# Projection of a hybrid decoder layer by seven of eight half products, keys normed in one operation per tile

## The chip, the cores and the metric

The kernel runs on one core of one Trainium2 chip. Its time is the device time of one execution in microseconds (us). The engines are TensorE (PE, its weight loads PEld), VectorE (DVE), ScalarE (ACT), GpSimd (POOL) and SyncE (SP, which issues DMAs); each runs its own instructions in order and waits for others by semaphores.

## The reference

Two layers over 512 prompt tokens and 8 decode tokens, all float32, D = 1024:

```python
h = x + W_out [ SB(xn) | RET(xn) | NSA(xn) ]      # xn = RMSNorm(x)
y = h + W_down relu(RMSNorm(h) W_up)^2

(sb_q, sb_k, sb_v, r_q, r_k, r_v, r_g, n_q, c_k, c_v, s_k, s_v, w_k, w_v,
 n_g) = jnp.split(xn @ w_in, cuts, axis=-1)          # w_in: 1024 x 3096
nsa_qk = lambda a, g: rope(rms_norm(hd(a), g), pos, 16, ROPE_THETA)   # 8 query heads
'n_q': nsa_qk(n_q, q_norm_g), 'c_k': nsa_qk(c_k, k_norm_g[0]),         # 3 kinds of keys,
's_k': nsa_qk(s_k, k_norm_g[1]), 'w_k': nsa_qk(w_k, k_norm_g[2])       # 2 heads each
'r_q': rope(r_q), 'r_k': rope(r_k) * HEAD_DIM ** -0.5, 'n_g': sigmoid(n_g)
```

Three attentions (stick-breaking, retention, sparse) follow, then the output product and the MLP. The decode tokens also read paged caches; the compressed cache (keys and values of 8 sequences, 16 items) is weighted, summed and mapped while the projection runs.

## The kernel before, in words

A loop over two layers runs four blocks: `project`, `stick_breaking_and_retention`, `sparse_attention`, `mix_and_mlp`. Each block ends with all engines meeting. The change touches `project` (lines 461 to 809), `cmp_buffer` (L292) and the constant `CMP_BUFS`.

`project` holds the normed tokens feature-major in `xt` (8 blocks k of 128 features by 520 tokens, split into two halves of 260 columns). The weights come in six chunks of 512 columns, in the order of `CHUNKS`, through a ring of three slots; SP loads the next chunk into a slot when `freed` says so (L272). There are 24 units, one per output tile of 128 columns. A unit is 16 products (L551: 8 blocks k times 2 halves, 128x128 weights against 260 columns) into two of the eight PSUM banks. ScalarE copies the tile to SBUF (L645), TensorE turns it back to token-major by 5 transposes (L537, `turn_back`), and ScalarE copies that into `big` (L632, `take_back`), the array `proj`. TensorE does unit u before it turns back unit u - 1. Every float32 product is two records of the trace.

Beside this: ScalarE, VectorE and TensorE norm the tokens first (L638 to L710). VectorE then waits for the 33 small loads (`small_ready`, L833) before it makes the row numbers (L720 to L724) by which GpSimd gathers the cache items (L301) into four buffers. GpSimd weights an item (L791), VectorE sums it over 8 (L730), TensorE pools two items after each of units 6 to 13 (L560), and L565 and L568 map them. After unit 11 (`TAIL`) the 24 gate columns follow (L576 to L584). VectorE squares and sums the query and key heads (L738 to L740), takes the roots, norms and turns the queries of five token tiles (L751 to L756, with the helper `rope`, L454 to L459), computes the gates by reciprocals (L761 to L765), and at last turns the retention heads and multiplies them by the decay (L775). GpSimd norms and turns the keys, tile by tile and kind by kind (L803, L804, `rope`, L809). After unit 19 TensorE turns queries and keys of all five tiles feature-major in one go (L526, copied by L609 and L612), after unit 23 the retention heads.

The MLP and the output product of `mix_and_mlp` already go by seven of eight half products: for a pair of output tiles, the blocks k are taken in pairs (LO and HI, even and odd), and four sums of weight blocks (L2279 to L2284) and four sums of the moving data let 28 products of 4 groups each, into bank 0 and bank 2 (L2042, L2052, L2072, L2078, L2106, L2112, L2116), stand for 32. In between ScalarE takes snapshots of bank 0 (L2210) and VectorE combines them with the other banks (L2304, L2336, L2338, L2365).

## Time and profile before

| | |
|---|---|
| time, median of 3 runs | 1883.16 us (1882.98 to 1883.17) |
| the profiled execution, its own time | 1886.09 us |
| its span in the trace | 1884.3 us |
| mean granted TensorE clock | 0.940 |
| TensorE busy | 1735.2 us (92%) |
| VectorE, ScalarE, GpSimd busy | 896.1, 517.0, 551.5 us |
| L551, the products of the projection | 349.1 us busy |

The projection blocks run from 28.5 to 229.4 us and from 953.8 to 1154.5 us of the span. A row of a timeline gives start, duration, engine, line and operation, what it writes and reads, how often in a row, and in brackets the idle time of the engine before it and what ended it.

### The profile page before, as it was taken

The page shows a single profiled execution, that of the slowest core. Times are in us where ns is not written, and L with a number is a line of the kernel's source. Part 1 is how long each engine was busy: PE and PEld are TensorE (multiplying, and loading weights), DVE is VectorE, ACT ScalarE, POOL GpSimd, SP SyncE. Part 2 cuts the span into 40 slices and gives each one's busy share as a digit, 9 for nine tenths or more (in the row PEclk, how much of TensorE's full clock was granted, in tenths as well). Part 3 has the DMA queues.
Part 4 walks back from the last instruction along what each step waited for, and adds up shares of the span by engine and source line. Part 5 has one row for each costly group of instructions (what it writes and reads, how often), then busy time and mean ns, then how long its engine had stood idle before and what let it go on. Part 6 is the DMA issues. An engine that isn't in the chain of part 4 may idle for free. (4 is left out here: it accounts for less than half of the span.)

```text
span 1884.3 us, 24981 instructions
## 1 busy us (share of the span) xinstructions
PE 1735.2 (92%) x9202; PEld 1391.0 (74%) x9202; DVE 896.1 (48%) x1721; ACT 517.0 (27%) x1309; POOL 551.5 (29%) x750
## 2 busy tenths in 40 slices
PE   5999877778989999999989998787889899999998
PEld 5888754445678888888878887444548788888887
DVE  4258355853454433344324655568435444444333
ACT  2122343446422201111111223355562221111102
POOL 0466201622122222222317461037112222121313
PEclk8999967889899999999999998788899999999999
DMA  6651041536322222222246213036281122222223
GB/s 214 227 176 45 1 126 68 185 117 233 104 89 90 84 72 75 83 90 90 90 155 226 92 43 102 24 124 234 92 254 48 57 79 89 90 90 89 90 90 135
DMA packets 107961, 210.25 MB, mean 112 GB/s; under 512 B 28160, under 2 KB 37168, under 8 KB 103360
## 3 DMA queue, kind: packets, MB, share of 16 engines
q1 hardware_dynamic: 92976, 141.52, 22.8%
q0 software_dynamic: 13824, 67.12, 10.3%
q8 instruction: 76, 1.25, 0.3%
q14 instruction: 45, 0.37, 0.1%
q10 hardware_dynamic: 1040, 0.00, 0.0%
HBM read 199.93 MB, written 17.06 MB: 115 GB/s over the span
## 5 line engine op out<-in xcount | busy, mean ns | idle before, releaser
L551 PE MATMUL ps<-xt,ring 128*128 128x260 f32 x1536 | 349.1, 386 | 8.8 <-DVE xt L710 8.8
L551 PEld LDWEIGHTS ps<-xt,ring 128*128 128x128 f32 x1536 | 290.8, 192 | 54.2 <-issue 9.9
L2210 ACT ACTIVATE tt<-ps 128x260 f32<-128x260 f32 x108 | 41.8, 387 | 354.8 <-PE ps L2106 236.1
L2210 ACT ACTIVATE scr<-ps 128x260 f32<-128x260 f32 x108 | 41.8, 387 | 354.6 <-PE ps L2106 228.9
L645 ACT ACTIVATE tt<-ps 128x520 f32<-128x520 f32 x48 | 29.0, 604 | 313.4 <-PE ps L551 313.4
L730 DVE TENSOR_REDUCE big<-tt 128x128 f32<-128x1024 f32 x32 | 61.3, 1943 | 108.9 <-POOL tt L791 54.5
L1372 PEld LDWEIGHTS ps<-cst,xt 128*128 128x128 f32 x328 | 38.9, 153 | 81.2 <-ACT xt L1435 52.2
L1513 DVE TENSOR_REDUCE small<-ps 128x1 f32<-128x512 f32 (+3 forms) x128 | 56.7, 485 | 86.6 <-PE ps L1357 86.1
L1372 PE MATMUL ps<-cst,xt 128*128 128x128 f32 x328 | 66.2, 316 | 33.6 <-ACT xt L1435 24.9
L2152 POOL TENSOR_TENSOR x_fm<-x_fm,scr 128x260 f32<-128x260 f32 x60 | 50.7, 845 | 157.8 <-DVE scr L2365 54.5
L2152 POOL TENSOR_TENSOR x_fm<-x_fm,tt 128x260 f32<-128x260 f32 x58 | 48.0, 827 | 164.3 <-DVE tt L2365 71.2
L2052 PE MATMUL ps<-big,ring 128*128 128x260 f32 x384 | 92.3, 382 | 0.0
L2042 PE MATMUL ps<-big,ring 128*128 128x260 f32 x384 | 92.3, 382 | 0.0
L2072 PE MATMUL ps<-big,ring 128*128 128x260 f32 x384 | 92.0, 382 | 0.0
L1425 ACT ACTIVATE xt<-ps,small 128x512 f32<-128x512 f32 (+3 forms) x128 | 67.2, 525 | 69.9 <-DVE small L1513 69.8
L2072 PEld LDWEIGHTS ps<-big,ring 128*128 128x128 f32 x384 | 73.0, 190 | 11.2
L2042 PEld LDWEIGHTS ps<-big,ring 128*128 128x128 f32 x384 | 73.0, 190 | 11.2
L2052 PEld LDWEIGHTS ps<-big,ring 128*128 128x128 f32 x384 | 72.9, 190 | 11.3
L1435 ACT ACTIVATE xt<-xt,small 128x512 f32<-128x512 f32 (+3 forms) x128 | 64.9, 557 | 34.1 <-DVE small L1498 34.1
L1925 POOL TENSOR_TENSOR tt<-ring,tt 128x1024 f32<-128x1024 f32 (+1 forms) x32 | 58.1, 1820 | 50.9 <-DVE scr L1759 37.8
L287 POOL DMA_INDIRECT ring<-in_cache_sb_k,row_i x16 | 15.7, 979 | 152.3 <-POOLq L901 136.5
L2178 POOL TENSOR_TENSOR big<-big 128x260 f32<-128x260 f32 x16 | 11.8, 737 | 161.0 <-ACT big L2215 161.0
(431 smaller groups left out, 3580.4 us busy)
## 6 DMA issues: line engine op xcount, KB each, us to landing
ring<-in_w_up SPq DMA_DIRECT2D x16, 2048.0 KB, 8.4
ring<-in_w_down SPq DMA_DIRECT2D x16, 2048.0 KB, 7.9
ring<-in_w_in SPq DMA_DIRECT2D x15, 2048.0 KB, 10.2
ring<-in_state_win_k SPq DMA_DIRECT2D x2, 2048.0 KB, 8.2
ring<-in_state_win_v SPq DMA_DIRECT2D x2, 2048.0 KB, 9.9
ring<-in_w_out SPq DMA_DIRECT2D x4, 1024.0 KB, 6.4
ring<-in_w_out SPq DMA_DIRECT2D x8, 512.0 KB, 9.0
out_s_win_k<-in_state_win_k SPq DMA_DIRECT2D x2, 2044.0 KB
```

The lines of the kernel that those rows point to most:

```text
L551: ins = pe.matmul(self.ps[:, 2 * (u % 2) + half, 0:H], w[:, k, f * P:(f + 1) * P], self.xtv[:, k, half * H:(half + 1) * H], start=(k == 0) ...
L730: dve.tensor_reduce(c_sum[i % 2], self.cmp_buffer(i).rearrange("p (i n) -> p n i", i=8), AXX, ALU.add).then_inc(c_summed, 1)
L1372: ins = pe.transpose(turn_bank(g)[:, b * P:(b + 1) * P], prob[slot(w, g)][:, b * P:(b + 1) * P], self.c("ident"))
L1425: act.activation(pr[:, 0:nk], bank(u, g)[:, 0:nk], ACT.Exp, bias=nmax[slot(u, g)], accum_out=rsum[:, slot(u, g):slot(u, g) + 1]).then_inc( ...
L1435: act.activation(pr, pr, ACT.Copy, scale=rcp[:, k:k + 1]).then_inc(normed, 1)
L1513: dve.tensor_reduce(nmax[slot(u, g)], bank(u, g)[:, 0:(qt + 1) * P], AXX, ALU.max, negate=True).then_inc(nmax_ready, 1)
L1925: pool.tensor_tensor(prod[half][:, 0:n * 256].rearrange("p (i n) -> p i n", i=n), self.slot(IT_K + b)[:, half * 1024:half * 1024 + n * 256 ...
L2042: ins = pe.matmul(bank(u, 0), w[:, lo(k), 0, :], mv[:, lo(k), h0], start=(k == 0), stop=True, skip_group_check=True)
L2052: ins = pe.matmul(bank(u, 1), w[:, hi(k), 0, :], mv[:, hi(k), h0], start=(k == 0), stop=True, skip_group_check=True)
L2072: ins = pe.matmul(bank(u, 0), w[:, hi(k), 1, :], tv[:, 3, k, :], start=False, stop=True, skip_group_check=True)
L2152: pool.tensor_tensor(x, x, t, ALU.add).then_inc(done, 1)
L2210: act.activation(tmp(u, j), bank(u, 0), ACT.Copy).then_inc(done, 1)
```

## The change

Units 0 and 1 are computed as before. The other 22 become 11 pairs p = 1 to 11. Each takes 28 products in seven groups of four, and its last two groups (`p4_p3`) run after the first two of the next pair. VectorE makes four sums of the tokens once per layer and four weight sums per pair (into unused parts of `proj`), and the combinations. Slot 0 to 2 are freed by the last products and sums that read them. The turns of queries and keys are spread over pairs 10 and 11, three blocks at a time through one bank; the cache items are summed in batches inside pairs 3 to 7 and pooled in pairs 4 to 8; their buffers become three. The squares of the heads move to ScalarE, in pair 8, roots and the first three query tiles to pair 9, the rest to pairs 10 and 11. The gates are computed on ScalarE as exp(-log(1 + exp(-x))), and GpSimd multiplies them and the decay in. On GpSimd the three kinds of keys of a tile are one operation each.

```diff
-CMP_BUFS = 4
+CMP_BUFS = 3
...
+        C_ITEMS, MAP_AT = 2 * NB, 9
+        sums_at = {3: (0, 3), 4: (3, 6), 5: (6, 9), 6: (9, 12), 7: (12, 16)}
+        pool_at = {4: (0, 2, 3), 5: (3, 5, 6), 6: (6, 8, 9), 7: (9, 11, 12), 8: (12, 14, 16)}
+        TAIL_AT, SQUARES_AT, NORM_AT, GATES_AT, QK_TURNS = 2, 8, 9, 10, (10, 11)
...
+        bank = lambda p, x: self.ps[:, 4 * (p % 2) + x, 0:H]
+        sample_bank = lambda u: self.ps[0:NB, 4 * ((u // 2 + 1) % 2) + 1, 264:264 + P]
-            self.freed[c] = ((mm_done, 4 * (c + 1)),) if c + SLOTS <= IT_KW else ()
-
-        fm = lambda u: self.tt[:, units[u][1] if units[u][0] == 0 else u % 2, :]
+            self.freed[c] = ((m_f, 2 * c + 1), (s_ready, 4 * (2 * c + 1))) if c + SLOTS <= IT_KW else ()
...
+                def turn_qk():
+                    pe.wait_ge(c_map_copied, 2)
+                    if n_turns >= 1:
+                        pe.wait_ge(t_copied, n_turns)
+                    pe.wait_ge(q_ready, t + 1)
+                    if second:
+                        pe.wait_ge(k_ready, t + 1)
...
                 def turn_back(u):
...
+                    p, x = divmod(u, 2)
+                    if p == 0:
+                        pe.wait_ge(plain_copied, 2)
+                    elif x == 0:
+                        pe.wait_ge(e11, p)
+                        pe.wait_ge(e12, p)
+                    else:
+                        pe.wait_ge(e21, p)
+                        pe.wait_ge(e22, p)
                     if u >= 1:
                         pe.wait_ge(out_ready, u)
+                    if p + 1 < NP:
+                        pe.wait_ge(e11, p + 1)
...
+                def p4_p3(p):
+                    w = weights(p)
+                    pe.wait_ge(n_3, p)
+                    for k in range(4):
+                        ins = pe.matmul(bank(p, 0), w[:, hi(k), 1, :], x_sum[3][:, k, :], start=False, stop=True,
+                                        skip_group_check=True)
+                    ins.then_inc(m_f, 1)
+                    pe.wait_ge(e22, p)
+                    pe.wait_ge(s_ready, 4 * p)
+                    for k in range(4):
+                        ins = pe.matmul(bank(p, 2), w_sum[3][:, k, :], self.xtv[:, hi(k), h1], start=False, stop=True,
+                                        skip_group_check=True)
+                    ins.then_inc(m_g, 1)
+
...
+                for p in range(1, NP):
+                    if p % 2 == 0:
+                        self.wait_item(pe, p // 2)
+                    if p == 2:
+                        pe.wait_ge(plain_copied, 2)
+                    if p >= 3:
+                        pe.wait_ge(e21, p - 2)
+                        pe.wait_ge(e11, p - 2)
+                    p1(p)
+                    if p in QK_TURNS:
+                        turn_qk()
+                    p2(p)
+                    if p in QK_TURNS:
+                        turn_qk()
+                    if p == TAIL_AT + 1:
+                        pe.wait_ge(tail_read, 1)
+                        pe.transpose(self.ps[:, 7, 384:512], tail_fm, ident).then_inc(tail_mm, 1)
...
+                    if p >= 2:
+                        p4_p3(p - 1)
+                    if p in QK_TURNS:
+                        turn_qk()
+                    if p in pool_at:
+                        pool_keys(*pool_at[p][0:2])
+                    pe.wait_ge(n_1, p)
+                    pe.wait_ge(s_ready, 4 * p - 1)
...
+                    for k in range(4):
+                        ins = pe.matmul(bank(p, 0), w_sum[1][:, k, :], x_sum[1][:, k, :], start=False, stop=True,
+                                        skip_group_check=True)
+                    ins.then_inc(m_c, 1)
+                    if p >= 3:
+                        pe.wait_ge(e12, p - 2)
+                    for k in range(4):
+                        pe.matmul(bank(p, 2), w_sum[0][:, k, :], x_sum[0][:, k, :], start=(k == 0), stop=True,
                                   skip_group_check=True)
+                    turn_back(2 * p - 2)
...
+                    if p in QK_TURNS:
+                        turn_qk()
+                    pe.wait_ge(n_2, p)
+                    for k in range(4):
+                        ins = pe.matmul(bank(p, 0), w_sum[2][:, k, :], x_sum[2][:, k, :], start=False, stop=True,
+                                        skip_group_check=True)
+                    ins.then_inc(m_e, 1)
+                    turn_back(2 * p - 1)
+                    if p in QK_TURNS:
+                        turn_qk()
+                    if p in pool_at:
+                        pool_keys(*pool_at[p][1:3])
...
@@ ScalarE @@
+                def snap(p, summed, u, h, done):
+                    act.wait_ge(summed, p)
+                    act.activation(fm(u)[:, h], bank(p, 0), ACT.Copy, scale=q_scale(p)).then_inc(done, 1)
+
+                def head_squares(t):
+                    n = rows(t)
+                    if t >= 2:
+                        act.wait_ge(sq_summed, t - 1)
+                    act.activation(sq_q[t % 2][0:n], pj[0:n, t, N_Q:N_Q + 512].rearrange("p (h d) -> p h d", d=HD), ACT.Square)
+                    act.activation(sq_k[t % 2][0:n].rearrange("p (c g) d -> p c g d", c=3), kview(t, n), ACT.Square
+                                   ).then_inc(sq_made, 1)
...
@@ VectorE @@
+                def sums_123(p):
+                    w = weights(p)
+                    if p == 1 or p % 2 == 0:
+                        self.wait_item(dve, p // 2)
+                    if p >= 2:
+                        dve.wait_ge(m_e, p - 1)
+                    dve.tensor_tensor(w_sum[0], w[:, LO, 1, :], w[:, HI, 1, :], ALU.add).then_inc(s_ready, 1)
+                    dve.tensor_tensor(w_sum[2], w[:, LO, 0, :], w[:, LO, 1, :], ALU.subtract).then_inc(s_ready, 1)
+                    dve.wait_ge(s_ready, 4 * p - 3)
+                    dve.tensor_tensor(w_sum[1], w_sum[0], w[:, LO, 0, :], ALU.subtract).then_inc(s_ready, 1)
+
+                def sum_4(p):
+                    if p >= 2:
+                        dve.wait_ge(m_g, p - 1)
+                    dve.wait_ge(s_ready, 4 * p - 1)
+                    dve.tensor_tensor(w_sum[3], weights(p)[:, HI, 0, :], w_sum[1], ALU.subtract).then_inc(s_ready, 1)
+
...
+                def sum_items(first, last):
+                    for i in range(first, last):
+                        dve.wait_ge(c_weighted, i + 1)
+                        if i >= 8:
+                            dve.wait_ge(c_pooled, i - 7)
+                        dve.tensor_reduce(c_sum[i % 8], self.cmp_buffer(i).rearrange("p (i n) -> p n i", i=8), AXX, ALU.add
+                                          ).then_inc(c_summed, 1)
+
+                def head_sums():
+                    for t in range(TILES):
+                        n = rows(t)
+                        dve.wait_ge(sq_made, t + 1)
+                        dve.tensor_reduce(msv[0:n, t, 0:8], sq_q[t % 2][0:n], AXX, ALU.add)
+                        dve.tensor_reduce(msv[0:n, t, 8:14], sq_k[t % 2][0:n], AXX, ALU.add).then_inc(sq_summed, 1)
+                    dve.wait_ge(sq_summed, TILES)
+                    dve.tensor_scalar(ms, ms, 1.0 / HD, EPS, ALU.mult, ALU.add).then_inc(var_ready, 1)
+
...
+                def queries(t):
...
+                    dve.tensor_copy(tq[0][0:n, 0:1], tq[1][0:n, 0:1]).then_inc(q_ready, 1)
...
+                sums_123(1)
...
+                for p in range(1, NP + 1):
+                    if p < NP:
+                        dve.wait_ge(m_b, p)
+                        dve.wait_ge(n_1, p)
+                        combine(p, 2 * p, h0, 1, e11)
+                    if p >= 2:
+                        dve.wait_ge(m_g, p - 1)
+                        combine(p - 1, 2 * p - 2, h1, 2, e12)
+                    if p < NP:
+                        sum_4(p)
+                    if p == 1:
+                        dve.tensor_copy(self.ident_b[:], self.c("ident"))
+                        dve.tensor_copy(self.sb_neg_b[:], stage[:, 0:128])
+                        dve.tensor_copy(self.nsa_neg_b[:], stage[:, 128:256])
+                        dve.tensor_copy(self.cmp_neg_b[:], stage[:, 256:320])
+                    if p in sums_at:
+                        sum_items(*sums_at[p])
+                    if p == SQUARES_AT:
+                        head_sums()
+                    if p == NORM_AT:
+                        head_roots()
+                        for t in range(3):
+                            queries(t)
+                    if p == 10:
+                        for t in range(3, TILES):
+                            queries(t)
+                        for t in range(2):
+                            ret_rope(t)
+                    if p == 11:
+                        for t in range(2, TILES):
+                            ret_rope(t)
+                    if p < NP:
+                        dve.wait_ge(m_e, p)
+                        dve.wait_ge(n_3, p)
+                        combine(p, 2 * p + 1, h1, 2, e22)
+                    if p + 1 < NP:
+                        sums_123(p + 1)
@@ GpSimd @@
-                    for j in range(3):
-                        kk = kview(t, n)[:, j]
-                        r = rsv[0:n, t, 8 + 2 * j:10 + 2 * j].unsqueeze(2).broadcast_to([n, 2, HD])
-                        link(pool.tensor_tensor(kk, kk, r, ALU.mult))
-                        link(pool.tensor_tensor(kk, kk, self.gk[0:n, j].unsqueeze(1).broadcast_to([n, 2, HD]),
-                                                ALU.mult))
-                        self.rope(pool, link, kk, 8, cosn[0:n, t, :].unsqueeze(1).broadcast_to([n, 2, 8]),
-                                  sinn[0:n, t, :].unsqueeze(1).broadcast_to([n, 2, 8]),
-                                  [z[0:n, 0:16].rearrange("p (g d) -> p g d", g=2) for z in tk], [n, 2])
+                    kk = kview(t, n)
+                    r = rsv[0:n, t, 8:14].rearrange("p (c g) -> p c g", c=3).unsqueeze(3).broadcast_to([n, 3, 2, HD])
+                    link(pool.tensor_tensor(kk, kk, r, ALU.mult))
+                    link(pool.tensor_tensor(kk, kk, self.gk[0:n].unsqueeze(2).broadcast_to([n, 3, 2, HD]), ALU.mult))
+                    self.rope(pool, link, kk, 8, cosn[0:n, t, :].unsqueeze(1).unsqueeze(1).broadcast_to([n, 3, 2, 8]),
+                              sinn[0:n, t, :].unsqueeze(1).unsqueeze(1).broadcast_to([n, 3, 2, 8]),
+                              [z[0:n].rearrange("p (c g d) -> p c g d", c=3, g=2) for z in tk], [n, 3, 2])
                     pool.tensor_copy(tk[0][0:n, 0:1], tk[1][0:n, 0:1]).then_inc(k_ready, 1)
+                for t in range(TILES):
+                    n = rows(t)
+                    pool.wait_ge(roped, t + 1)
+                    x = pj[0:n, t, R_Q:R_V].rearrange("p (h d) -> p h d", d=HD)
+                    pool.tensor_tensor(x, x, dec[0:n, t, :].unsqueeze(2).broadcast_to([n, 8, HD]), ALU.mult
+                                       ).then_inc(ret_ready, 1)
+                for n, tiles, made in ((P, slice(0, 4), 3), (NB, slice(4, 5), 4)):
+                    pool.wait_ge(gate_made, made)
+                    x = pj[0:n, tiles, R_G:R_G + 256]
+                    pool.tensor_tensor(x, x, e_rg[0:n, tiles, :], ALU.mult)
```

## Rows read from the trace of the kernel before

**Rows 1.** The page, part 1: busy time, share of the span, instructions.
```profile
PE 1735.2 (92%) x9202; PEld 1391.0 (74%) x9202; DVE 896.1 (48%) x1721; ACT 517.0 (27%) x1309; POOL 551.5 (29%) x750
```
**Rows 2.** The windows: busy us (and count) per engine, granted clock, DMA share, GB/s.
```profile
80.00:120.00 40.00, 40.00 (x207) 34.98 (x206) 21.36 (x12) 6.45 (x15) 36.35 (x23) 1.00 0.59 200
...
237.50:255.00 17.50, 14.98 (x51) 11.57 (x51) 15.81 (x25) 6.20 (x5) 0.00 (x0) 0.50 1.09 288
188.00:194.30 6.30, 3.87 (x33) 3.02 (x31) 0.00 (x0) 4.39 (x12) 4.92 (x22) 1.00 0.00 0
```
**Rows 3.** The timeline of TensorE in the projection of the first layer.
```profile
67.19 0.71 PE L537 MATMUL ps<-cst,tt 128*128 128x128 f32 x5
67.73 7.18 PE L551 MATMUL ps<-xt,ring 128*128 128x260 f32 x32
...
75.29 7.18 PE L551 MATMUL ps<-xt,ring 128*128 128x260 f32 x32
...
188.05 0.82 PE L526 MATMUL ps<-cst,big 128*128 128x128 f32 x6
...
194.30 7.28 PE L551 MATMUL ps<-xt,ring 128*128 128x260 f32 x32
...
223.22 0.71 PE L537 MATMUL ps<-cst,tt 128*128 128x128 f32 x5
...
229.39 0.61 PE L906 MATMUL ps<-sb_neg_b,ident_b 128*128 128x128 bf16 x8 [0.60 <-PEq L504]
```
**Rows 4.** The timeline of TensorE in the MLP of the first layer.
```profile
880.72 1.92 PE L2042 MATMUL ps<-big,ring 128*128 128x260 f32 x8
...
892.99 1.92 PE L2042 MATMUL ps<-xt,ring 128*128 128x260 f32 x8
```
**Rows 5.** The timeline of VectorE after the token norm, layers 0 and 1.
```profile
51.35 0.23 DVE L716 CAST ident_b<-cst 128x128 bf16<-128x128 f32 x1 [15.60 <-DMA g<-in_norm_g]
...
52.60 0.17 DVE L723 CAST row_i<-row_f 128x8 uint32<-128x8 f32 x1
...
975.51 0.23 DVE L716 CAST ident_b<-cst 128x128 bf16<-128x128 f32 x1 [14.43 <-DMA g<-in_norm_g]
```
**Rows 6.** The timeline of VectorE in the MLP: a combination, a weight sum.
```profile
905.95 0.43 DVE L2365 TENSOR_TENSOR scr<-scr,ps 128x260 f32<-128x260 f32 x1 [2.25 <-ACT scr L2210]
...
912.82 0.69 DVE L2279 TENSOR_TENSOR scr<-ring 128x512 f32<-128x512 f32 x1
```
**Rows 7.** The timelines of GpSimd and VectorE in the sparse attention.
```profile
341.73 2.38 POOL L1925 TENSOR_TENSOR tt<-ring,tt 128x1024 f32<-128x1024 f32 x1
...
341.94 2.73 DVE L1752 TENSOR_TENSOR tt<-ring,tt 128x512 f32<-128x512 f32 x1
```
**Rows 8.** The timelines of GpSimd and VectorE over the cache items.
```profile
80.58 0.98 POOL L301 DMA_INDIRECT tt<-in_cache_cmp_k,row_i  x1 [0.15 <-issue]
81.58 2.36 POOL L791 TENSOR_TENSOR tt<-tt,pos_k 128x1024 f32<-128x1024 f32 x1
...
83.97 1.94 DVE L730 TENSOR_REDUCE big<-tt 128x128 f32<-128x1024 f32 x1 [1.56 <-POOL tt L791]
```
**Rows 9.** The timelines of VectorE and GpSimd at heads' squares, norms and turns.
```profile
140.89 1.09 DVE L740 TENSOR_REDUCE stat<-big 128x14 f32<-128x896 f32 x1
...
152.53 0.69 DVE L751 TENSOR_TENSOR big<-big,scr 128x512 f32<-128x512 f32 x1
...
155.74 0.70 DVE L751 TENSOR_TENSOR big<-big,scr 128x512 f32<-128x512 f32 x1
...
205.27 0.69 DVE L775 TENSOR_TENSOR big<-big,cst 128x512 f32<-128x512 f32 x1
...
208.13 0.69 DVE L775 TENSOR_TENSOR big<-big,cst 128x512 f32<-128x512 f32 x1
...
152.57 0.90 POOL L803 TENSOR_TENSOR big<-big,scr 128x128 f32<-128x128 f32 x1 [23.56 <-DVE scr L744]
...
171.90 0.40 POOL L803 TENSOR_TENSOR big<-big,scr 128x128 f32<-128x128 f32 x1
```

More of the change, by code:

```diff
@@ L593, in _ @@
[L593 to L596 removed]
+                p4_p3(NP - 1)
+                turn_ret(0)
+                turn_ret(1)
+                turn_back(2 * NP - 2)
+                turn_back(2 * NP - 1)
+                for t in range(2, TILES):
+                    turn_ret(t)
             @block.scalar
             def _(act):
[L600 removed]
@@ L686, in _ @@
+                for t in range(2, TILES):
+                    copy_ret(t)
             @block.vector
```

414 lines of the change are left out of this document (239 added, 175 removed).

## The prediction

> **What bounds the kernel now.** I read the page first: TensorE is busy for 92% of the span, no other engine for half of it [rows 1]. So I went to the windows. In the projection TensorE is busy for 40.00 of 40 us at the full granted clock, while VectorE works for about half and GpSimd for 36 of the 40 (the first of [rows 2]). The timeline of TensorE then shows what fills it: unit after unit of 7.56 us from one start to the next (67.73, 75.29), with 0.54 us of transposes in each [rows 3]. These three rows repeat for all 24 units of both layers, and none of them carries a wait. Hence a microsecond of products taken out of the projection is a microsecond of the end, as long as what feeds the products comes in time. That is a question to VectorE and GpSimd, which now get work that TensorE waits for.
>
> **What it removes.** The MLP runs the same scheme: 28 products take 892.99 - 880.72 = 12.27 us there, with all its waits met [rows 4]. Two units of before take 15.12 us. A pair of after takes 12.27 + 2 x 0.54 of transposes = 13.35 us. That is 1.77 less, by 11 pairs 19.5 us per layer. The first two units stay.
> The turn of queries and keys costs 194.30 - 188.05 = 6.25 us in one piece, in which TensorE is busy for 3.87 [rows 2, 3]: it waits for ScalarE's copies. After, it is ten turns of three transposes, each with a group of products before the next one. A transpose takes 0.54 / 5 = 0.11 us, so eight turns cost 0.33 and the two of the decode tile about 0.2: 3.0 us. Gain 3.2 us per layer.
> The end of the projection, from the last unit's products to the next block, is 229.39 - 223.22 = 6.2 us [rows 3]. After, two of the five retention turns come ahead of the last two `turn_back`; I get 5.6 us by following the copies of ScalarE, 0.6 less. The gates' logs and exponentials stand in ScalarE's queue just there, which keeps it from being more.
> The products of the gate columns, of the pooling and of the mapping stay as they are. Sum: 23.3 us per layer, 46.6 in both.
>
> **The merged keys on GpSimd.** One tile is now 3 times two products of 128 columns and six small operations. After it is one time with 384 columns. A product of 128 columns takes 0.40 us alone and 0.90 beside VectorE [rows 9], one of 1024 takes 2.36 [rows 8]; on the line between these, 384 columns take about 1.0. With six small ones of 0.2 to 0.3 a tile is then near 4 us. By itself it is worth nothing: before, the turns waited for ScalarE (3.87 us busy of 6.30 [rows 2]). After, every second turn needs the keys of one tile: five such turns in some 30 us, one in 6, and the roots come 10 us ahead of the first. 4 us against 6 is cover enough, and I cost it at nothing. If GpSimd took 7 for a tile, the last turns would wait some 2 us each.
>
> **What it adds, and where it lies.** ScalarE gets four copies of half a tile per pair for the two of a whole one, squares and more gate functions; it is idle for over 80% of these windows [rows 2]. I follow VectorE instead, which is in order. Let S be the moment when the sums of pair p must be there (7.0 us after the start of the pair, behind 16 products); the next S is 13.35 later, 13.8 with pooling. After S VectorE does: combination 0.43 and the fourth sum 0.69 [rows 6]; the guests (items, squares, norms); combination 0.43; three sums of the next pair, 2.1. Without guests it needs 3.7 us of 13.4. The DMAs (gathers, and the next chunk's load, which is issued 5 us later than before) stay far ahead of use.
> (a) Small loads, pair 1. The first `turn_back` now waits for the first combination, which stands behind `small_ready` and the row numbers. The first two units start at 28.5, are two times 7.0 of products and lose about 1.9 to the norm of the tokens ahead of them, as before: pair 1 starts at 44.5. TensorE gets to the `turn_back` behind 16 products, at 44.5 + 7.0 = 51.5 us; the loads land at 51.35, row numbers take about 1.0 [rows 5], then 0.43: 52.8. Cost 1.3 us. In layer 1 (953.8 + 15.7) the pair starts at 969.5, the loads land at 975.5, 6.0 behind it instead of 6.9: 0.4 us. Together 1.7. Bounds: 0 and 3.
> (b) Items, pairs 3 to 7. A sum over an item takes 1.94, a weighting 2.36, the issue of the gather 0.98 [rows 8]. With three buffers GpSimd may be two items ahead of VectorE. So of a batch of three the first two are ready, and the third comes after the first sum: 1.94 + 1.1 + 2.4 = 5.5, and its sum ends at 7.4. Then 0.43 and 2.1: VectorE is done at 1.1 + 7.4 + 2.5 = 11.1 of 13.8. It is close enough that the fourth item in pair 7 (its gather must land, then 2.4 and 1.94) takes it over by some 0.6.
> Now the port. In the sparse attention GpSimd starts a product of 2.38 at 341.73, and VectorE's sum of two SBUF operands that starts at 341.94 takes 2.73 [rows 7] instead of about 0.7; it ends 0.6 after GpSimd's. A reduction beside GpSimd takes its 1.94 [rows 8]. So each weight sum that meets a weighting can wait for its end. Least 0; most three sums of 2.7 for three of 0.7: 6 us more, 17.1 against 13.8, a wait of 3.3 per pair. GpSimd weights in 7 of 14 us and mostly in the batch itself; I take two meetings, 1.2 us each, 13.5 of 13.8 and now and then over: 1.5 us per layer for pairs 4 to 8.
> The Trainium skill, SBUF — State Buffer, "Who interferes with whom", says that the pair of ports shared by the two engines is an exclusive lock, held for the whole instruction, against a VectorE instruction with two SBUF inputs, and that a reduction never contends. The trace agrees (2.73 beside 2.38, 1.94 unchanged). By that rule the cost of the sums would be the remainder of GpSimd's running product, on average half of 2.36 for each sum that meets one: the same 1.2.
> (c) Squares, pair 8. Five times 1.1 us of reductions [rows 9], fed by ScalarE, whose last squares wait for its copies: I get 10.7 after S, with the rest 13.3 of 13.8. Cost 0, bounds 0 and 3.
> (d) Norms, pairs 9 and 10. A query tile is 155.74 - 152.53 = 3.2 us [rows 9]. Pair 9: 1.1 + roots 1.3 (five small operations of a quarter) + 3 x 3.2 + 2.5 = 14.5; due 13.8 + three turns 1.0 = 14.8. Pair 10: 1.1 + 2 x 3.2 + two retention tiles of 2.86 less the 0.69 that goes to GpSimd [rows 9] 4.4 + 2.5 = 14.4; due 13.35 + 1.7 of turns = 15.0. Both only just fit alone, and GpSimd's keys are beside them with products of 1.0 instead of 0.4. In the rows of before GpSimd gave way (0.90 for 0.40) and VectorE did not. I take 1 us per query tile: 2.3 us of wait per layer for both. Bounds: 0, and twice 5.
> The next blocks start earlier and find the same: their transfers start with them.
> Sum: 46.6 - 1.7 - 2 x 1.5 - 2 x 2.3 = 37.3 us. The profiled execution of before took 1886.1 (span 1884.3 and 1.8 around it), so one like it would take 1848.8. The median of the runs is 2.9 lower; from it 1883.2 - 37.3 = 1845.9, my forecast.
>
> **Rivals.**
> 1. VectorE becomes the bound. Pairs 4 to 8 wait 3.0 each, pairs 10 and 11 4 each: 23 x 2 = 46, and of 44.9 nothing is left at the very worst; with about half of that, 10 us more per layer than I took, it is 1845.9 + 20 = 1866. For it: VectorE's 14.5 of 14.8 and the port. Against: GpSimd works only half of the time and mostly during reductions.
> 2. No wait at all beside (a): 1883.2 - 44.9 = 1838.3. For it: every sum above fits without the port.
> 3. Slower: the clock. Granted is 1.00 in the projection, even in 188.0 to 194.3, where TensorE is busy for 3.87 of 6.30, but 0.50 in 237.5 to 255.0 with 14.98 of 17.50 busy [rows 2]. So a fall is not read from the busy share alone. If waits at the start of each pair dropped it to 1.2 GHz, a pair's 12.3 us of products would be 24.6. It decides from three pairs of the 22 on (37.3 / 12.3); if pairs 8 to 10 of both layers fell, 1845.9 + 6 x 12.3 = 1920. Against: my waits are of 1 to 2 us, and the waits inside 188.0 to 194.3 cost no clock before. The Trainium skill, TensorE: Matmul & The Clock Gate, Part 1, has the engine fall to half rate when it has been idle; that would need longer waits than these rows show here.
> 4. The gain is given back in the next blocks, because a load or the cache gathers become late there: GpSimd and the DMAs, whose share is 1.09 in 237.5 to 255.0 [rows 2], would hold it. If it holds half of the gain, 1883.2 - 18.6 = 1864.6. Against: they are issued in that block, and move with it.
>
> **How the numbers follow.** Forecast 0.60, its own range 1839 to 1854; rival 1 0.18; rival 2 0.12; rival 3 0.04; rival 4 0.06. A measurement of this kernel tells 0.2%, 3.8 us. Faster holds all but rival 3 and the last end of rival 1: 0.94; within 0.2%: 0.02; slower: 0.04. The range goes from below rival 2 to 1863, which leaves out rival 3, most of rival 4's and 1's far ends.
>
> **What would show it.** Right: pairs start 13.4 to 14 us apart, TensorE's idle time before the products with sums (the `w_sum` groups) under 3 us per layer, the granted clock 1.00, the second block starting 19 us earlier. If the port is the cause of a wait, weight sums of 1.5 to 2.7 us stand just ahead of it. (a) is right if the first `turn_back` waits for VectorE behind the small loads. The forecast is wrong if pairs 4 to 11 are more than 15.5 us apart, if weight sums of all pairs take over 2 us, if the turns wait for keys, or if the later blocks last longer than before.

## The result and the profile after

The changed kernel takes 1865.3 us (median of four, 1861.93 to 1866.09), the one before 1883.16 (median of four, 1882.98 to 1885.07): ratio 0.9907 with a 95% interval of 0.9892 to 0.9921. It is faster, by 17.9 us, and not by the 37.3 forecast: 1865.3 lies above the range. The profiled execution took 1865.1 with a span of 1863.2, against 1886.1 and 1884.3.

The page of the changed kernel, part 1 (columns as in [rows 1]):

```profile
PE 1699.5 (91%) x9026; PEld 1355.8 (73%) x9026; DVE 976.8 (52%) x1823; ACT 541.0 (29%) x1391; POOL 547.8 (29%) x604
```
TensorE lost 35.7 us of work [rows 1], and the span 21.1. So products did go, and idle time came in.

The timeline of TensorE, the start and the end of the projection of layer 0 and of layer 1 (start, duration, idle before and who ended it), and a pair of layer 0:

```profile
27.87 15.92 PE L637 MATMUL ps<-xt,ring 128*128 128x260 f32 x64 [4.08 <-DVE xt L905]
...
71.15 2.02 PE L605 MATMUL ps<-xt,ring 128*128 128x260 f32 x8
...
84.73 1.92 PE L605 MATMUL ps<-xt,ring 128*128 128x260 f32 x8
...
218.10 0.61 PE L1166 MATMUL ps<-sb_neg_b,ident_b 128*128 128x128 bf16 x8 [0.60 <-PEq L527]
...
942.42 15.95 PE L637 MATMUL ps<-xt,ring 128*128 128x260 f32 x64 [4.70 <-DVE xt L905]
...
1132.15 0.61 PE L1166 MATMUL ps<-sb_neg_b,ident_b 128*128 128x128 bf16 x8 [0.60 <-PEq L527]
```
From the first product (L637) to the first of the next block (L1166) the projection takes 190.23 and 189.73 us, 380.0 together. Read in the same way, before had 28.52 to 229.39 and 953.83 to 1154.50, 401.5 together. They are 21.6 shorter where the span is 21.1 shorter, so nothing to speak of was given back outside: 724.3 us between the two projections in this execution, 724.4 before. The sum of both projections is the ruler for all that follows, since it repeats: a second profiled execution of the same kernel (e12 below) has 380.0 again, though its total is 4.9 us shorter. It is good to about 1 us and not to a tenth. The first two units of layer 0 (L637) take from 15.8 to 17.2 us in one execution or another, ahead of everything that the runs below change (15.8 here, 16.6 in e12), and the wait that follows in pair 1 takes up part of it (1.74 here, 0.40 in e12).

The same timeline, the groups of products that wait in pairs 1, 4, 5, 8, 10, 11 and 12 of layer 0:

```profile
52.55 0.74 PE L587 MATMUL ps<-cst,tt 128*128 128x128 f32 x5 [1.74 <-DVE tt L929]
...
93.09 1.99 PE L672 MATMUL ps<-tt,big 128*128 128x260 f32 x8 [0.82 <-DVE big L918]
...
107.74 1.99 PE L672 MATMUL ps<-tt,big 128*128 128x260 f32 x8 [0.45 <-DVE big L918]
...
148.67 2.02 PE L626 MATMUL ps<-xt,big 128*128 128x260 f32 x8 [0.77 <-DVE tt L929]
...
179.53 2.02 PE L626 MATMUL ps<-xt,big 128*128 128x260 f32 x8 [1.43 <-DVE tt L929]
...
197.55 2.96 PE L626 MATMUL ps<-xt,big 128*128 128x260 f32 x8 [2.51 <-DVE tt L931]
...
210.61 2.02 PE L626 MATMUL ps<-xt,big 128*128 128x260 f32 x8 [0.69 <-DVE tt L929]
```
Each bracket is TensorE's idle time, and the name in it is what ended it: a combination (L929, L931) in five of them, a weight sum (L918) in pairs 4 and 5. In layer 1 the same groups wait 1.01, 0.79, 0.54, 1.20, 1.42, 2.52 and 0.40. None of it existed before [rows 3].

What VectorE and GpSimd did in front of the second of these waits, from their timelines:

```profile
85.11 1.95 DVE L939 TENSOR_REDUCE big<-tt 128x128 f32<-128x1024 f32 x1 [1.81 <-POOL tt L1043]
...
87.29 1.87 DVE L915 TENSOR_TENSOR big<-ring 128x512 f32<-128x512 f32 x1
89.08 0.68 DVE L916 TENSOR_TENSOR big<-ring 128x512 f32<-128x512 f32 x1
89.69 3.26 DVE L918 TENSOR_TENSOR big<-big,ring 128x512 f32<-128x512 f32 x1
...
86.22 2.38 POOL L1043 TENSOR_TENSOR tt<-tt,pos_k 128x1024 f32<-128x1024 f32 x1
...
90.03 2.36 POOL L1043 TENSOR_TENSOR tt<-tt,pos_k 128x1024 f32<-128x1024 f32 x1
```
A weight sum takes 0.68 alone (L916 here) and 1.87 or 3.26 beside a weighting; the last one starts 0.34 ahead of the weighting and ends 0.56 behind it. The reduction keeps its 1.95.

The windows of the three norm pairs (us, busy time of PE, PEld, DVE, ACT, POOL, granted clock, DMA share, GB/s):

```profile
172.00:189.00 17.00, 15.57 (x84) 13.10 (x83) 16.52 (x37) 5.08 (x16) 16.04 (x30) 1.00 0.00 1
189.00:207.90 18.90, 16.30 (x75) 12.93 (x73) 18.36 (x44) 5.88 (x19) 8.86 (x13) 0.91 0.00 1
197.50:207.90 10.40, 10.26 (x43) 8.04 (x43) 10.07 (x22) 1.83 (x7) 2.68 (x3) 0.84 0.01 2
```
VectorE is busy for 97% of all three stretches. That looks like an engine that has become the bound, as rival 1 has it; the experiments ask whether it is.

### The profile page after: what moved, and what is told of

Its sections match the earlier page's. It is cut to its first block and busy times, and to the rows that moved or that the text cites. A ratio compares the mean times of both kernels' runs of the same rounds, so it can differ in the third digit from the quotient of the medians.

```text
span 1863.2 us, 24809 instructions
## 1 busy us (share of the span) xinstructions
PE 1699.5 (91%) x9026; PEld 1355.8 (73%) x9026; DVE 976.8 (52%) x1823; ACT 541.0 (29%) x1391; POOL 547.8 (29%) x604
## 5 line engine op out<-in xcount | busy, mean ns | idle before, releaser
L1632 PE MATMUL ps<-cst,xt 128*128 128x128 f32 x328 | 66.0, 316 | 35.7 <-ACT xt L1695 28.7
L2564 DVE TENSOR_TENSOR tt<-tt,ps 128x260 f32<-128x260 f32 x36 | 15.3, 425 | 88.5 <-PE ps L2312 88.5
L2564 DVE TENSOR_TENSOR scr<-scr,ps 128x260 f32<-128x260 f32 x36 | 15.3, 425 | 84.9 <-PE ps L2312 84.9
L1617 PE MATMUL ps<-tt 64*128 64x512 f32 (+3 forms) x256 | 58.4, 537 | 0.0
```

The costliest lines, as they stand in the source:

```text
L1617: pe.matmul(bank(u, g)[:, 0:nk], self.tt[p, T_NQ + r, qt * P:(qt + 1) * P], self.tt[p, (T_SK, T_WK)[br - 1], 0:nk], start=False, stop=True ...
L1632: ins = pe.transpose(turn_bank(g)[:, b * P:(b + 1) * P], prob[slot(w, g)][:, b * P:(b + 1) * P], self.c("ident"))
```

## The experiments

Theory A: TensorE waits because VectorE, in order, does work that nobody needs yet (items, queries, retention tiles, row numbers) ahead of combinations and sums that TensorE needs now, and the port shared with GpSimd makes that work long enough to matter. Rival B: VectorE with the port has become full, so that its order is of no use. Times are medians, each ratio against before on the same chip.

**e1: GpSimd's keys left out.** One copy that only signals stands for their eight operations per tile.

```
-  kk = kview(t, n)
...
-  link(pool.tensor_tensor(kk, kk, r, ALU.mult))
...
-  pool.tensor_copy(tk[0][0:n, 0:1], tk[1][0:n, 0:1]).then_inc(k_ready, 1)
+  pool.tensor_copy(tk[0][0:n, t:t + 1], self.gk[0:n, 0, 0:1]).then_inc(k_ready, 1)
```


> The changed kernel with the norm and rope of the keys on GpSimd left out (the keys stay unnormed), so that nothing of GpSimd runs beside the queries in pairs 9 to 11. Theory A, the shared port: VectorE's operations meet GpSimd's products of 384 columns there, a query tile takes 4.1 us for 3.1, and 2 to 3 us of it are on the path of pairs 9 and 10 each. Then query tiles fall to 3.0 to 3.2 us, the waits of TensorE before the last group of pairs 9 and 10 (1.4 and 2.5 us) go, with them the fall of the clock behind the second: 5 to 6 us per layer, 1854 us. Theory B, the volume of work on VectorE alone fills the pairs and the port matters little: the waits shrink by under 1 us each, and the time stays above 1861 us.

Measured 1853.9 (1848.45 to 1857.34), ratio 0.9842, interval 0.9812 to 0.9873; projections 368.8, 11.1 less. The timeline of VectorE of e1, starts of two query tiles:

```profile
167.26 0.69 DVE L960 TENSOR_TENSOR big<-big,scr 128x512 f32<-128x512 f32 x1
...
169.84 0.68 DVE L960 TENSOR_TENSOR big<-big,scr 128x512 f32<-128x512 f32 x1
```
and of the changed kernel:

```profile
167.63 0.69 DVE L960 TENSOR_TENSOR big<-big,scr 128x512 f32<-128x512 f32 x1
...
171.70 0.72 DVE L960 TENSOR_TENSOR big<-big,scr 128x512 f32<-128x512 f32 x1
```
A query tile is 2.58 us without the keys beside it and 4.07 with them (the five tiles of the changed kernel take 4.07, 4.17, 3.19, 4.28 and 4.13). The waits of pairs 10 and 11 are gone, those of 4, 5 and 8 are not; one of 1.44 stays at pair 12. So the port with GpSimd's keys is in the waits of pairs 10 and 11.

**e2: GpSimd's weighting of the items left out** (a copy of one column signals instead), **e3: norm and rope of queries and retention left out on VectorE** (likewise).

> The changed kernel with the weighting of the cache items on GpSimd left out (one column is copied in its place; gathers, sums and pooling stay). Theory A, the port and the late item: weight sums of 1.9 and 3.3 us in pairs 3 and 4 fall to 0.7, the last item of a batch is there in time, and the waits in pairs 4, 5 and 8 (0.8, 0.5 and 0.8 to 1.2 us idle) go: 2.5 to 3 us per layer, 1860 us. Theory B, the waits in pairs 4 to 8 come from the batch of reductions itself (three of 1.9 us): the waits stay within 0.3 us and so does the time within 1 us, 1864 to 1866.

> The changed kernel with the norm and rope of the queries and the rope of the retention heads on VectorE left out. This prices all waits of pairs 10 to 12 together. Theory A: they are 12 to 13 us in both layers, the clock's fall with them, so 1852 to 1853 us, and TensorE is granted full clock through pair 11. A rival that lays the lost time outside the projection (later blocks) expects at most 5 us, 1860 or more.

e2: 1857.4 (1856.49 to 1858.32), ratio 0.9867, 0.9845 to 0.989; projections 373.5. The waits of pairs 4, 5 and 8 are gone and those of 10 and 11 (1.42, 2.51) are as they were. e3: 1847.5 (1842.44 to 1851.91), ratio 0.9816, 0.9785 to 0.9847; projections 364.4, and the waits of pairs 10 to 12 gone. It came out 5 us below what I expected of it. So the waits of the two places come and go independently. What e2 takes away is more than the port: the third item of a batch is also ready earlier (VectorE waits 1.81 for it in the rows above), and e2 doesn't separate the two.

**e4: the change without its merge.** The three kinds of keys are done one by one, as before; all else is the change.

```
-  kk = kview(t, n)
...
+  for j in range(3):
+      kk = kview(t, n)[:, j]
...
```


> The changed kernel with the three kinds of keys in operations of their own, as before the change. Theory A: GpSimd's operations are shorter (0.4 to 0.9 us), so a query tile costs VectorE 3.2 to 3.4 us for 4.1 and the waits of pairs 9 and 10 shrink by 1 to 2 us each; but a tile of keys takes 8 to 10 us for 4.9, five take 40 to 50, and the turns of the last key tiles wait for GpSimd by 2 to 8 us per layer. Net 1868 to 1880 us. Rival, the merge is worth nothing here: 1864 to 1866. Rival, the merge does harm through the port: below 1862.

Measured 1886.7 (1878.79 to 1888.88), ratio 1.0014, 0.9998 to 1.003; projections 403.7. All of the gain is gone, more than I expected. The timeline of TensorE of e4:

```profile
178.05 0.52 PE L554 MATMUL ps<-cst,big 128*128 128x128 f32 x3 [2.49 <-POOL scr L1061]
...
197.33 0.87 PE L554 MATMUL ps<-cst,big 128*128 128x128 f32 x3 [4.47 <-POOL scr L1061]
...
219.57 3.35 PE L626 MATMUL ps<-xt,big 128*128 128x260 f32 x8 [2.79 <-DVE tt L929]
```
and the window:

```profile
189.00:207.90 18.90, 14.43 (x62) 11.95 (x61) 11.35 (x31) 5.63 (x17) 16.89 (x56) 0.82 0.00 0
```
Now the turns (L554) wait for GpSimd's signal of a tile of keys, up to 4.5 us here and 6.00 in layer 1, and the clock goes with them (0.82). A tile of keys takes 9.5 us (signals at 177.4, 186.9, 196.6). Merged, it takes about 5:

```profile
173.16 0.82 POOL L1054 TENSOR_TENSOR big<-big,scr 128x384 f32<-128x384 f32 x1
...
177.90 0.83 POOL L1054 TENSOR_TENSOR big<-big,scr 128x384 f32<-128x384 f32 x1
...
183.72 0.82 POOL L1054 TENSOR_TENSOR big<-big,scr 128x384 f32<-128x384 f32 x1
```
(these are starts of tiles on GpSimd in the changed kernel, 4.7 and 5.8 apart). With the turns placed where they are, the merge is what the half products stand on: 23.7 us of projection, some of it through the clock. Whether unmerged keys would do with later turns, no run tried.

**e7: the merge alone, in the kernel before.**

> The kernel before, with only the norm and rope of a tile's three kinds of keys merged into one operation each on GpSimd. Theory A (before, nobody on the path waits for the keys: the turns there wait for ScalarE's copies; the merge is worth some 21 us only together with the half products, where the turns are spread over the pairs and TensorE comes to them early): 1883.2, within 1.5 us. Rival B (the merge is a gain by itself, through the port: shorter GpSimd work lets VectorE's norms end earlier): 1879 or less.

Measured 1882.78 (1878.88 to 1885.52), ratio 1.0004, 0.9993 to 1.0015: no difference. The windows of e7, and then of before, over the same stretch:

```profile
28.00:195.00 167.00, 164.58 (x887) 142.95 (x888) 87.49 (x134) 32.81 (x85) 75.60 (x77) 0.98 0.39 133
```
before:

```profile
28.00:195.00 167.00, 164.05 (x887) 142.47 (x888) 81.84 (x135) 32.85 (x85) 89.86 (x157) 0.99 0.39 133
```
GpSimd has 14.3 us less to do and VectorE is busy for 5.7 more with the same work: 80 fewer operations on GpSimd, each longer. That VectorE's extra time is waiting for these longer operations fits e1 and e4, but no row here shows it by itself. Neither engine was on the path before.

**e5: pair 1's first combination ahead of the small loads.**

```
+  dve.wait_ge(m_b, 1)
+  dve.wait_ge(n_1, 1)
+  combine(1, 2, h0, 1, e11)
   dve.wait_ge(self.tables_ready, 16)
   dve.wait_ge(self.small_ready, self.n_small)
...
-  if p < NP:
+  if 1 < p < NP:
```


> The changed kernel, with one thing moved on VectorE: in pair 1 its first combination stands ahead of the wait for the small loads and of the row numbers, instead of behind them. Theory A (the wait at pair 1 is the queue order of VectorE: 1.74 in layer 0 and 1.01 in layer 1 before the first turn_back, plus what follows from it): both of those waits go, the row numbers (about 1 us) still fit before the sums of pair 2, 1865.3 - 3 = 1862.5. Rival B (TensorE is early by as much at the next place and waits there, since the small loads still land at the same time and VectorE does the same work before pair 2's sums): the waits at 93 and 107 us grow by what is saved, total within 1 us of 1865.3. Rival C (the wait comes from the products' own banks): no row changes.

Measured 1865.07 (1857.55 to 1868.89), ratio 0.9912, 0.9888 to 0.9936; projections 380.6. The wait of pair 1 is gone in both layers, and nothing is gained: in layer 0 the waits behind it grew (0.82 became 1.25, 0.77 became 1.34). That is rival B's reading. In layer 1 something else is in it: pair 4 no longer waits (0.79 before), pair 5 waits 1.78, and the clock falls behind that wait (the group takes 3.44 for 1.99, granted 0.79 from 1016 to 1024), so that the pair takes 17.66 where 14.04 is usual. About 1.8 of these 3.6 us are the clock. The run shows that the wait at pair 1 was the queue order; that its whole gain goes back to later waits, it shows for layer 0 only.

**e9: the items behind.** In pairs 3 to 7 VectorE sums two items ahead of the second combination and the next pair's three sums, and the rest behind them.

```
-  sum_items(*sums_at[p])
+  sum_items(sums_at[p][0], sums_at[p][0] + 2)
...
   if p + 1 < NP: sums_123(p + 1)
+  if p in sums_at: sum_items(sums_at[p][0] + 2, sums_at[p][1])
```


> The changed kernel, with one order changed: in pairs 3 to 7 the third and fourth sum over an item stand behind the combination and the sums that TensorE needs next, on VectorE. Theory A (order: pairs 4, 5 and 8 are 0.96, 0.60 and 1.04 us longer than the pairs of the kernel with all three orders, and VectorE has the time): these three intervals of layer 0 become 11.5 to 11.8, 2.6 us per layer, 1865.1 - 5.2 = 1860. Rival B (the port: the sums meet GpSimd's weighting wherever they stand, and the waits move to other pairs): the waits change place, 1863 to 1867. The waits of pairs 10 to 12 stay in both.

Measured 1854.69 (1851.31 to 1860.29), ratio 0.9868, 0.985 to 0.9886; projections 373.7. The waits of pairs 4, 5 and 8 are gone. A window of e9:

```profile
80.00:120.00 40.00, 40.00 (x208) 34.96 (x207) 37.38 (x27) 9.10 (x25) 27.34 (x16) 1.00 0.50 163
```
VectorE is busy for 37.4 of 40 us here, more than in the changed kernel, and TensorE does not wait once. The order alone brings the 6.3 us that e2 got by leaving out the work (373.7 and 373.5). The meetings at the port are still there, as long as before. The timeline of VectorE of e9:

```profile
91.78 3.02 DVE L924 TENSOR_TENSOR big<-ring,big 128x512 f32<-128x512 f32 x1
...
101.94 3.25 DVE L918 TENSOR_TENSOR big<-big,ring 128x512 f32<-128x512 f32 x1
```
They only lie where TensorE isn't waiting yet. So rival B is wrong for the items.

**e6: part of the norms behind.** The same for pairs 9 to 12 (shortened here): of five query and five retention tiles five stand ahead of the sums, five behind.

```
-  for t in range(3):
-      queries(t)
...
+  guests = {9: (queries, 0, 2), 10: (queries, 3, 4), 11: (ret_rope, 1, 2), 12: (ret_rope, 4, 5)}
+  if p in guests:
+      for t in range(*guests[p][1:]):
+          guests[p][0](t)
...
   if p + 1 < NP: sums_123(p + 1)
+  if p == 9: queries(2)
+  if p == 10: queries(4), ret_rope(0)
+  if p == 11: ret_rope(2), ret_rope(3)
```


> The changed kernel, same work, but in pairs 9 to 12 VectorE does part of its norms behind the sums that TensorE needs next, instead of all of them ahead: pair 9 two query tiles, then combination and sums, then the third; pair 10 one ahead, then combination and sums, then the last query tile and the first retention tile; pair 11 one ahead and two behind; the fifth retention tile after pair 11. Theory A (the 13.5 us of waits and clock of pairs 10 to 12 in both layers are order: VectorE has the time over three pairs, 16.5 of 17.0 busy and 18.4 of 18.9, but TensorE's sums stand behind all of it): most of that comes back, waits there under 2.5 us in both layers together and the granted clock 0.98 or more from 189 to 208; 1865.3 - 11 = 1854. Rival B (VectorE with the port's waits is full over the three pairs, so order only moves the waits: to the turns that need the queries' transposes or to the last pairs): 1861 to 1865, waits at the turns. Rival C (GpSimd's keys are the limit once TensorE comes earlier, a tile each 5.5 us): waits of the transposes of keys for GpSimd, about 1858.

Measured 1859.3 (1848.95 to 1862.6), ratio 0.987, 0.9846 to 0.9894; projections 370.4, 9.5 less. The window of e6 to set beside the changed kernel's 16.30 busy at 0.91:

```profile
189.00:207.90 18.90, 17.00 (x89) 13.86 (x87) 17.37 (x45) 7.92 (x26) 7.98 (x12) 1.00 0.00 1
```
No sum and no turn of pairs 9 to 12 waits any more. What is left, 1.76 before a `turn_back` of the end, is the last combination behind two retention tiles, which e11 takes up. The total came out 5 us above what I expected. In the profiled execution the block between the projections was 3.1 us longer than in the changed kernel (727.4), which I come back to below the table.

**e8: all three orders, e10: all but pair 1's, e11: e8 with one retention tile of pair 11 ahead, e12: the change once more.**

> The changed kernel with three orders of VectorE changed together: first combination of pair 1 ahead of the small loads, part of the norms of pairs 9 to 12 behind the sums, and in pairs 3 to 7 the third and fourth sum over an item behind the combination and the sums. Nothing is left out. Theory A (all three waits are order in VectorE's queue, and independent): 1865.3 less 22.1 of waits and clock in both layers, of which some 3 stay: about 1846, near the forecast of 1845.9. Rival B (the port's waits fill VectorE whatever the order): 1855 to 1860, with waits in pairs 4 to 8 that only change place. Rival C (items behind the sums delay GpSimd's next weighting by their buffers, the squares and norms begin later): waits at the turns of pairs 10 and 11, about 1852.

> The kernel with all three orders, with the first combination of pair 1 put back behind the small loads. Theory A (moving it alone gave nothing, since VectorE had no slack before pair 4's wait and the 1.7 us came back there; with the later orders there is slack, so it counts): pair 1 waits 1.4 and 1.0 us again, and nothing behind takes it back: 1848.9 + 2.4 = 1851.3. Rival B (what is lost at pair 1 is made up by shorter waits behind, as when it was moved alone): within 1 us of 1848.9.

> The kernel with all three orders, with one retention tile of pair 11 moved from behind its combination to ahead of it, into the 1.12 us in which VectorE waits there. Theory A (the 1.75 us of TensorE's wait in front of the last two turn_backs is the last combination of pair 11, at 203.30, behind two retention tiles, though its products end at 201.0): the wait shrinks to about 0.4, 1848.9 - 2 x 1.3 = 1846.2. Rival B (the combination of pair 11's other half then comes too late for the group that adds to it): a wait of about 0.3 to 1 us there instead, within 1 us of 1848.9.

> The changed kernel as it is, beside the others of this call, so that they are compared on one chip. Both theories: 1862 to 1866, waits of pairs 1, 4, 5, 8 and 10 to 12 as before, and the fall of the clock after the 2.5 us wait where it comes again.

| kernel | median (lowest to highest) | ratio, 95% interval | projections |
|---|---|---|---|
| before | 1881.98 (1878.83 to 1883.34) | 1 | 401.5 |
| e12, the change | 1861.12 (1860.24 to 1862.51) | 0.9895, 0.988 to 0.991 | 380.0 |
| e9 | 1854.69 (1851.31 to 1860.29) | 0.9868, 0.985 to 0.9886 | 373.7 |
| e10 | 1850.58 (1847.53 to 1850.92) | 0.9835, 0.9822 to 0.9848 | 364.6 |
| e8 | 1848.85 (1847.13 to 1852.2) | 0.9828, 0.981 to 0.9845 | 362.1 |
| e11 | 1851.02 (1840.96 to 1852.87) | 0.982, 0.9797 to 0.9844 | 361.7 |

(e8 was measured apart from the others, beside before at 1881.99.) In the projections the orders add up: 6.3 for the items, 9.1 for the norms (e9 to e10), 2.5 from e10 to e8. Of these 2.5 only 1.4 lie in pair 1 (0.2 in layer 0, 1.2 in layer 1); 0.6 are the first two units of layer 0, which the order doesn't touch. The 1.4 are what e5 did not get: moving the first combination is worth something once VectorE has slack behind it.

The totals show less: e8, e10 and e11 are 15 to 18 us below the change in the projections and 10 to 12 in the medians. Median less projections is 1480.5 for before, 1481.1 for e12 and 1481.0 for e9, but 1486.0 to 1489.3 for the four kernels with the norms moved (e6, e8, e10, e11). The runs without that order scatter too (up to 1485.3, the first four executions of the change), so this may be the executions or something of that order that reaches beyond the projection; no run separates the two. In e8 no group of products waits for a sum or a combination over 0.25 us; only the end is left:

```profile
203.82 0.74 PE L587 MATMUL ps<-cst,tt 128*128 128x128 f32 x5 [1.75 <-issue]
```
That is the timeline of TensorE of e8. In e11 this wait is 0.52, but the last products of pair 11 (L626) wait 0.49 instead. From the start of pair 11 to the next block e11 is 0.5 and 0.65 us shorter than e8 in the two layers; in the sums only 0.4 is seen, since its first two units took 0.7 longer, and the totals cannot tell either from nothing. e8, e10 and e11 can't be told apart by their totals either. They are 10 to 12 us faster than the change, with the same work in them.

One stretch of the changed kernel, and the same stretch of e12, by the windows. First the block behind the projection, in the changed kernel:

```profile
237.50:246.00 8.50, 8.50 (x25) 5.00 (x24) 8.32 (x13) 2.51 (x2) 0.00 (x0) 0.50 0.71 212
```
and e12, with a second line for the stretch of pair 11:

```profile
237.50:246.00 8.50, 8.50 (x45) 5.78 (x44) 8.32 (x13) 3.42 (x3) 0.00 (x0) 0.98 0.68 201
197.30:207.60 10.30, 9.78 (x47) 7.79 (x48) 10.16 (x23) 2.79 (x12) 2.85 (x3) 1.00 0.01 2
```
The same code at half clock (0.50, 1.2 GHz) and nearly all at full clock (0.98, 2.4 GHz): between the projections one execution takes 724.3 us and the other 719.5. Such differences are between executions and not between kernels.

The wait of 2.51 in pair 11 stands unchanged in the change, e12, e2, e5 and e9, ten passes over both layers. Behind it the clock fell in six of them (the next group takes 2.54 to 3.54 us) and stayed full in four (2.02). In the change it fell in both layers, in e12 in layer 1 alone.

## Why the prediction was wrong

Sign right, size half. In its own steps, both layers together:

| step | forecast | measured |
|---|---|---|
| gross gain | 46.6 | 43.1 |
| (a) small loads, pair 1 | 1.7 | 2.5 (e10 to e8), 1.4 of it in pair 1 |
| (b) items and port, pairs 4 to 8 | 3.0 | 6.3 (e9) |
| (d) norms, pairs 10 to 12 | 4.6 | 9.1 in e9 to e10, 9.5 in e6 |
| not in the forecast: the order at the end | 0 | 3.7, what e8 has over the gross; its two waits of 1.75 are 3.5 |
| net, in the projections | 37.3 | 21.6 |

The gross gain is read from layer 1 of e11, 180.16 with 1.0 of waits for VectorE in it: without these a projection is 179.2, two are 358.4, and before had 401.5; the change's 380.0 has 21.6 of waits and clock. **The products' part held**: 71.15 to 84.73 is 13.58 with one transpose of the tail, so the 13.35 was right, and in e8, without waits, pair 10 with its five turns takes 15.02 for the 15.0 of the forecast. The pooling costs 3.6 us per layer after as before. Missing are, per layer, about 0.5 in the ten turns (3.5 for 3.0), 0.5 at the end of e11 (6.15 behind its own wait, 5.6 as forecast in the change: 212.47 to 218.10), and 0.2 in the pair whose `turn_back` is of the decode tile alone, which before had as cheaply. The rest I can't place.

**The step that failed is the timing of VectorE in (b) and (d).** The two failed in different ways.

**In (b), the size of one meeting at the port.** I took two meetings of 1.2 us, half of GpSimd's 2.36 each. In pair 3 the batch of items ended when I had said (8.7 us after S, the moment when the sums are due, for 8.5), but the two meetings cost 1.2 (1.87) and 2.6 (3.26) on top of 0.68, others 2.2 (2.83): VectorE was done 14.6 us after S for the forecast 13.5, and the next S was due after 13.9. A sum that starts just ahead of a weighting still ends behind it, so it pays all of it and not the average remainder. The Trainium skill, SBUF — State Buffer, "Who interferes with whom", calls the port an exclusive lock. The trace agrees as far as the sum waits for the whole of GpSimd's operation (3.26 beside 2.36) and the reduction does not wait (1.95 as ever); it does not show that the one that starts first keeps the other out. The average over half was my addition.

**In (d), the sum, and pair 11 left out of it.** The price of a meeting was right there: with 1 us on top of 3.2 a query tile is 4.2, and the five took 3.2 to 4.3, 4.0 on average (2.58 with no keys beside them, which I hadn't known). But with 1 us per tile pair 9 has 14.5 + 3 = 17.5 against 14.8 and pair 10 14.4 + 2 = 16.4 against 15.0, which is 4.1 per layer, and I wrote 2.3. The waits that these two pairs cause are 1.43 and 2.51, 3.9 together. With 4.1 in place of 2.3 the forecast would have been 1849.5. Pair 11, with three retention tiles ahead of its last combination, stood in no sum at all, nor did the two operations that GpSimd now has there beside it (one of VectorE takes 1.27 for 0.41).

Behind both stands a due time for a whole pair. I took the order as given, all guests ahead, and asked whether VectorE's work fits into 13.4 to 15 us. But what TensorE needs are single operations in the middle of that work, and in five of the seven waits it is a combination, which is due before the sums are. e8 does the same work on the same engines, VectorE nearly full (37.4 of 40 us in e9's window), and its projections are 17.9 us shorter than the change's. So **rival 1** named nearly the measured total (1866) with half of the mechanism, and that the number fits is luck: the port is real, for e1 and e2 each take away the waits of one place, but VectorE did not become the bound; its order was. In pairs 10 and 11 a wait needed both, the port and the order, and goes when either goes (e1, e6); in pairs 4, 5 and 8 the same holds with the late third item counted to the port (e2, e9). The wait of pair 12 doesn't need the keys: 1.44 stays in e1, where only GpSimd's decay products are left beside it, and it goes with the order in e6.

**The merge** was costed at nothing "by itself", and e7 shows that to be true of before. In the kernel after, it carries the whole gain (e4). I had the condition in the text (4 us against 6 for a tile; the turns wait if it were 7). A tile took 4.7 to 5.8, so the cover was nearly used up, and unmerged, at 9.5, it would not have been there.

**Rival 3, the clock.** It fell in the changed kernel behind the wait of 2.51 us: the next group of products takes 2.96 for 1.92, 0.84 granted in 197.5 to 207.9. In layer 0 of e12 there is a wait of 2.52 at the same place, a group of 2.02 and 1.00. From that group to the next block the change takes 20.55 us and e12 20.27, because the wait that follows is 0.69 where the clock fell and 1.59 where it didn't: VectorE is late anyway, and TensorE uses up its own idle time. Over the ten passes this stretch takes 20.25 to 20.27 where the clock stayed and 20.25 to 21.14 where it fell, so the fall cost from nothing to 0.9 us there. I had held against a fall that my waits are of 1 to 2 us; in e5 it fell behind one of 1.78 and cost 1.8. In e4, with waits of 2.5 to 6 us, it did cost (0.82 over 18.9 us), how much of the 23.7 I can't separate.

**Rival 4** is false for the change: nothing was given back between or behind the projections beyond what executions differ by. **(c)**, the squares, was costed at nothing; the wait in pair 8 (0.77, 1.20), ahead of the last products of pair 7, is gone in e9 with the squares unmoved, so it belongs to the items of pair 7. Of the 19.4 us missed in the medians, 12.3 are waits and clock (21.6 for 9.3), 3.5 are gross gain, and the rest is that the first four executions lay higher: measured again as e12 the same kernel gains 20.9.

What stays open: what decides whether the clock falls behind the same wait, and in the block behind the projection, in one execution and not in the next; and whether the 5 us or so that the totals of e6, e8, e10 and e11 lack against their projections come with their order.

## What to carry to other kernels

When work is given to an engine that feeds the bound one, don't ask whether its total fits into the period: put a due time on each operation that the bound engine waits for, and let everything else stand behind it in the queue. Beside a helper engine's operation of 2.4 us a two-input sum of 0.7 took from 1.2 to 2.6 us longer, so price such a meeting at the whole length of the helper's operation and then count the meetings. Add the terms up again before you write the total down: a slip of 3.6 us cost as much here as any wrong price. A part that is worth nothing alone (the merge) can be what the rest depends on; say from which point it decides, and compare parts only within the version in which they matter.

## What the runs showed of the hardware

- A VectorE sum with two SBUF operands that starts 0.34 us ahead of a GpSimd product of 2.36 ended 0.56 behind it: 3.26 for 0.68. It is no single case: the next pair has 3.25 with a start 0.33 ahead. I had expected that who is first goes first.
- Fewer and longer GpSimd operations free GpSimd and load VectorE: 14.3 us less there, 5.7 us more busy here for the same work (e7). With 24 short operations a tile of keys the query tiles beside them took 2.8 to 3.2 us (e4), with 8 longer ones 3.2 to 4.3, with none 2.58 (e1).
- Behind the same wait of 2.5 us the granted clock fell in six passes of ten (groups of 2.54 to 3.54 us) and stayed full in four (2.02); once it fell behind a wait of 1.78 (e5).
